# Index scores of an even and an odd head in turn on the two partition halves, and the index weights ahead of a rotation

### What does this kernel compute?

```python
def _index_scores(qi, ki, wi):
    s = jnp.einsum('bqhd,bld->bqhl', qi, ki).astype(jnp.float32) * (IDX_DIM ** -0.5)
    return jnp.einsum('bqhl,bqh->bql', jax.nn.relu(s), wi.astype(jnp.float32))

def _select(scores, qpos, topk):
    keypos = jnp.arange(scores.shape[-1])
    allowed = keypos[None, :] <= qpos[:, None]
    scores = jnp.where(allowed[None], scores, -jnp.inf)
    _, sel = lax.top_k(scores, topk)
    valid = sel <= qpos[None, :, None]
    return sel, valid
```

### What does the change do?

It issues the scores by pairs of heads p = 0 to 15 instead of heads. Inside a pair the matmuls alternate: the first product of the even head, the first of the odd head, the second of the even head, and so on. Behind a pair come four k chunks instead of two. `sc_bank` gives each head of a pair its own bank: in tiles 1 to 3 (one bank a head) an even pair takes banks 2 and 3 and an odd one 0 and 1; from pair 12 on (tile 4, two banks a head) each pair takes all four. Ahead of pair 1 PE waits for `ki_e` and `wib_ready`; from pair 2 on for the relus of pair p - 2, from pair 12 on for those of pair p - 1. `GA_FILL` has 4 and 4 in place of four times 2, with its indices shifted by two everywhere. On DVE `q_rope(0)` moves behind the writing of `WIB`.

```diff
@@ -98,7 +98,7 @@
         + [(4, 0), (4, 4), (4, 1), (4, 2), (4, 3)] + [(c, r) for c in (5, 6, 7) for r in range(4)])
 ROWS = (P, P, P, P, GRP * 16)
 FILL = [(3, 3 if j % 3 < 2 and j < 33 else 2) for j in range(len(JOBS))]
-GA_FILL = (2,) * 26 + (6, 6)
+GA_FILL = (4, 4) + (2,) * 22 + (6, 6)
 STEPS = 45
 WIDE = 4 * 544
 
@@ -295,7 +295,8 @@
 
         def sc_bank(j):
 
-            return 2 - 2 * (j % 2)
+            p, odd = j // 2, j % 2
+            return 2 * odd if p >= 12 else 2 - 2 * (p % 2) + odd
 
         V1 = PB[:, 2:4, 0:RH]
         XT = [(0, 16)] + [(16 + P * j, P) for j in range(4)] + [(RP, RS)]
@@ -692,29 +693,30 @@
 
                 pe.wait_ge(qi_split, l + 1)
                 pe.wait_ge(v1_ev, l + 1)
-                j = 0
-                for r in range(1, 5):
+                for p in range(16):
+                    r = 1 + p // 4
                     c0, n = PTILES[r]
-                    for h in range(IH):
-                        if j >= 2:
-                            pe.wait_ge(sc_relu, l * 32 + j - 1)
-                            apart(pe, started)
-                        if j == 1:
-                            pe.wait_ge(ki_e, l + 1)
-                            pe.wait_ge(wib_ready, l + 1)
-                            apart(pe, started)
-                        hp = slice(ID * (h % 2), ID * (h % 2) + ID)
-                        for k0 in range(0, KW[r], 512):
-                            k1 = min(k0 + 512, KW[r])
-                            for i, (x, y) in enumerate(((QIh[h // 2], KDh), (QIl[:, h // 2], KDh), (QIh[h // 2], KDl))):
-                                mm = pe.matmul(PB[0:n, sc_bank(j) + k0 // 512, 0:k1 - k0], x[hp, c0:c0 + n], y[hp, k0:k1],
-                                               start=(i == 0), stop=(i == 2))
-                        mm.then_inc(sc_mm, 1)
-                        if j < 28:
-                            q_chunks(2)
-                        else:
-                            ga_chunks(GA_FILL[j - 28])
-                        j += 1
+                    if p == 1:
+                        pe.wait_ge(ki_e, l + 1)
+                        pe.wait_ge(wib_ready, l + 1)
+                        apart(pe, started)
+                    if p >= 2:
+                        pe.wait_ge(sc_relu, l * 32 + (2 * p - 2 if p < 12 else 2 * p))
+                        apart(pe, started)
+                    c = p % 4
+                    for k0 in range(0, KW[r], 512):
+                        k1 = min(k0 + 512, KW[r])
+                        for i, (x, y) in enumerate(((QIh[c], KDh), (QIl[:, c], KDh), (QIh[c], KDl))):
+                            for odd in range(2):
+                                hp = slice(ID * odd, ID * odd + ID)
+                                mm = pe.matmul(PB[0:n, sc_bank(2 * p + odd) + k0 // 512, 0:k1 - k0], x[hp, c0:c0 + n],
+                                               y[hp, k0:k1], start=(i == 0), stop=(i == 2))
+                                if i == 2 and k1 == KW[r]:
+                                    mm.then_inc(sc_mm, 1)
+                    if p < 14:
+                        q_chunks(4)
+                    else:
+                        ga_chunks(GA_FILL[p - 14])
 
 
                 pe.wait_ge(kv_ready, l + 1)
...
@@ -730,7 +732,7 @@
                         tr = pe.transpose(PB[0:n, 2 + t % 2, 256 + P * h:256 + P * h + P], VT[:, h, c0:c0 + n],
                                           ident[:, :])
                     tr.then_inc(kv_t, 1)
-                    ga_chunks(GA_FILL[4 + t])
+                    ga_chunks(GA_FILL[2 + t])
 
 
                 pe.wait_ge(ik_in, (l + 1) * (16 * NB))
...
@@ -1266,13 +1268,14 @@
                         act.wait_ge(sc_mm, l * 32 + j + 1)
                         if j >= 2:
                             act.wait_ge(sc_acc, l * 32 + j - 1)
+                        nb = (KW[r] + 511) // 512
                         act.activation(RELU_P[j % 2][0:n, 0:KW[r]],
-                                       PB[0:n, sc_bank(j):sc_bank(j) + 2].rearrange("p b k -> p (b k)")[:, 0:KW[r]],
+                                       PB[0:n, sc_bank(j):sc_bank(j) + nb].rearrange("p b k -> p (b k)")[:, 0:KW[r]],
                                        ACT.Relu).then_inc(sc_relu, 1)
                         if j % 4 == 3 and j < 28:
                             q_evac(j // 4 + 1)
-                        if j >= 28:
-                            for u in ga_done(j - 28):
+                        if j in (29, 31):
+                            for u in ga_done((j - 29) // 2):
                                 ga_evac(u)
                         j += 1
                 for t, (c0, n) in enumerate(TILES):
...
@@ -1731,7 +1734,6 @@
                     dve.wait_ge(evac_done[s], l * PAIR_USES + slot_use(QH) + c // 2 + 2)
                     rope(Q[0:32, c, :], QCOS[:, :], QSIN[:, :], rope_swap(ROT // 2), ROPE[0:32, :])
 
-                q_rope(0)
                 dve.wait_ge(ki_e, l + 1)
                 dve.tensor_scalar(WKN[:, 1:4, ID:ID + IH], WKN[:, 1:4, ID:ID + IH], SC_WI, None, ALU.mult)
                 own.link(dve.tensor_scalar(WKN[0:16, 4, ID:ID + IH], WKN[0:16, 4, ID:ID + IH], SC_WI, None, ALU.mult))
@@ -1740,6 +1742,7 @@
                 for g in range(2):
                     e = dve.scalar_tensor_tensor(WIB[:, g, :], PB[:, 1, 0:RS], SC_WI, pick[:, g, :], ALU.mult, ALU.mult)
                 e.then_inc(wib_ready, 1)
+                q_rope(0)
 
                 j = 0
                 for r in range(1, 5):
```

More of the change, by code:

```diff
@@ L766, in _ @@
                     ik_transposes(t)
-                    ga_chunks(GA_FILL[10 + t])
+                    ga_chunks(GA_FILL[8 + t])
                     if t % 4 == 0 and t > 0:
@@ L775, in _ @@
                 mm.then_inc(ss_mm, 1)
-                ga_chunks(GA_FILL[26])
+                ga_chunks(GA_FILL[24])
                 pe.wait_ge(ss_relu, l * 5 + 5)
@@ L787, in _ @@
                 mm.then_inc(w_mm, 1)
-                ga_chunks(GA_FILL[27])
+                ga_chunks(GA_FILL[25])
                 jobs = l * len(JOBS)
@@ L1293, in _ @@
                     act.dma_start(vd, VN[0:n, t, :]).then_inc(out_v, 16)
-                    for u in ga_done(4 + t):
+                    for u in ga_done(2 + t):
                         ga_evac(u)
@@ L1313, in _ @@
                         relu_scores(t // 4 - 1)
-                    for u in ga_done(10 + t):
+                    for u in ga_done(8 + t):
                         ga_evac(u)
@@ L1320, in _ @@
                 e.then_inc(ss_relu, 1)
-                for u in ga_done(26):
+                for u in ga_done(24):
                     ga_evac(u)
@@ L1328, in _ @@
                 act.dma_start(BLK[:, :], a["c_blk"]).then_inc(blk_in, 16)
-                for u in ga_done(27):
+                for u in ga_done(25):
                     ga_evac(u)
```

### What did one profiled run look like?

One profiled execution on the slowest core, in us unless ns is written; L12 is line 12 of the kernel. 1 busy time (PEld: TensorE's weight loads), 2 busy tenths in 40 slices (PEclk: granted clock), 3 DMA queues, 4 the chain that ended last, 5 costly groups with the idle time before them and its releaser, 6 DMA issues.

```text
span 2473.9 us, 44209 instructions
## 1 busy us (share of the span) xinstructions
PE 2283.6 (92%) x17087; PEld 2121.3 (86%) x17087; DVE 1291.0 (52%) x2258; ACT 815.4 (33%) x1432; POOL 848.4 (34%) x448
## 2 busy tenths in 40 slices
PE   7998999998889999999899989999987989999995
PEld 7887888896679899999897878888765889999995
DVE  3779566653266713223686875757233664223145
ACT  3234332324322513223333433332343134223233
POOL 4322121235434333333532222222454342333340
PEclk9999999999999999999999999999999999999998
DMA  4322111137643222222432221212576231222230
GB/s 138 125 69 68 43 52 52 52 102 265 217 134 94 71 74 85 85 85 85 114 121 54 71 57 44 60 44 61 188 242 204 90 103 52 85 85 85 85 94 37
DMA packets 331207, 239.41 MB, mean 97 GB/s; under 512 B 10648, under 2 KB 310920, under 8 KB 331064
## 3 DMA queue, kind: packets, MB, share of 16 engines
q1 hardware_dynamic: 303624, 152.33, 22.0%
q0 software_dynamic: 21248, 77.07, 9.0%
q10 hardware_dynamic: 6192, 8.01, 1.0%
HBM read 232.42 MB, written 4.96 MB: 96 GB/s over the span
## 4 chain that ended last, share of the span: by engine, by line
PE 74%; DVE 10%; issue 8%; ACT 4%; POOL 2%; DMA 2%; DVEq 1%; ACTq 0%; POOLq 0%
PE PS L588 52%; PE PS L569 10%; PE PS L940 2%; PE PB L710 2%; POOL KVB L500 2%; PE PB L954 1%; PE PB L852 1%; PE PB L825 1%; DMA KVB<-in_cache_k_dram,IDXH 1%; ACT KTR L1435 1%; DVE TK L1778 1%; PE PB L1004 1%; DVE X L1667 1%; DVE top L1774 1%; PE PB L837 1%
## 5 line engine op out<-in xcount | busy, mean ns | idle before, releaser
L452 POOL TENSOR_TENSOR WL<-ST,WH 128x1024 fp32r<-128x1024 f32 x290 | 703.9, 2428 | 1397.7 <-ACT WH L1124 1397.3
L588 PE MATMUL PS<-AXh,WH 128*128 128x280 f32 x2656 | 602.3, 309 | 14.0 <-POOL WL L452 9.3
L1124 ACT CAST WH<-ST 128x1024 fp32r<-128x1024 f32 x290 | 303.4, 1047 | 856.5 <-PE PS L588 709.1
L588 PE MATMUL PS<-AXl,WH 128*128 128x280 f32 x2656 | 569.6, 296 | 0.0
L588 PE MATMUL PS<-AXh,WL 128*128 128x280 f32 x2656 | 566.4, 295 | 0.0
L588 PEld LDWEIGHTS PS<-AXh,WH 128*128 128x128 f32 x2656 | 429.1, 193 | 39.7 <-issue 23.6
L588 PEld LDWEIGHTS PS<-AXl,WH 128*128 128x128 f32 x2656 | 432.7, 193 | 0.0
L588 PEld LDWEIGHTS PS<-AXh,WL 128*128 128x128 f32 x2656 | 430.1, 193 | 0.0
L588 PE MATMUL PS<-AHh,WH 128*128 128x280 f32 x1152 | 244.0, 293 | 3.8 <-DVE AHl L2073 3.4
L588 PE MATMUL PS<-AHl,WH 128*128 128x280 f32 x1152 | 244.6, 294 | 0.0
L588 PE MATMUL PS<-AHh,WL 128*128 128x280 f32 x1152 | 242.9, 292 | 0.0
(11 more groups left out here) (288 smaller groups left out, 3262.5 us busy)
## 6 DMA issues: line engine op xcount, KB each, us to landing
ST<-in_w_in_dram SPq DMA_DIRECT2D x114, 512.0 KB, 3.8
ST<-in_w_up_dram SPq DMA_DIRECT2D x64, 512.0 KB, 4.1
ST<-in_w_down_dram SPq DMA_DIRECT2D x64, 512.0 KB, 4.1
ST<-in_w_conv_out_dram SPq DMA_DIRECT2D x16, 512.0 KB, 4.1
ST<-in_w_attn_out_dram SPq DMA_DIRECT2D x16, 512.0 KB, 4.2
ST<-in_w_o_dram SPq DMA_DIRECT2D x16, 512.0 KB, 4.1
XIN<-in_x_prompt_dram ACTq DMA_DIRECT2D x4, 512.0 KB, 8.0
o_y_dram<-NAT ACTq DMA_DIRECT2D x4, 512.0 KB, 2.6
```

The lines of the kernel that those rows point to most:

```text
L452: pool.tensor_tensor(WL[slot][:, :, :], ST[s][:, :, :], WH[slot][:, :, :].bitcast(F32), ALU.subtract).then_inc(lo_done[s], 1)
L588: mm = pe.matmul(out[:, h, 0:RH], x[:, k, :], y[:, k, RH * h:RH * h + RH], start=(k == 0 and y is hi and x is WH[slot]), stop=(k == KC - 1 ...
L1124: act.copy(WH[slot][:, :, :], ST[s][:, :, :]).then_inc(hi_done[s], 1)
```

### How fast was the old version?

| | us |
|---|---|
| median of 3 runs | 2475.42 |
| lowest and highest | 2473.84, 2480.20 |
| the profiled execution | 2475.72 |
| its span, first to last instruction | 2473.9 |
| mean granted TensorE clock | 0.962 of 2.4 GHz |

### Faster or slower?

New time over old: 0.9835, so faster.

The changed kernel takes **2437.5 us** (median of 4 runs, 2431.5 to 2439.6), the kernel before 2474.6 in the same runs. The ratio is 0.9835, 95% interval 0.9811 to 0.9859. The profiled execution took 2436.8 us, its span is 2435.0, so 38.9 less than the span of before. The forecast was 2440 with a range of 2432 to 2455. Lines behind the diff's second piece (L298) are shifted by one to three in the changed kernel: L710, L588, L452, L1755, L1767 and L1774 are now L712, L589, L453, L1758, L1770 and L1777.

What follows compares the result with a forecast made beforehand. PE paces the score stage, DVE's search what follows. Per layer PE gains 19.4 us (7.5 up to pair 2, 11.9 behind), DVE gets 1.4 back: 18.0 saved, twice 36.0; 2475.7 - 36.0 = 2439.7, forecast 2440, range 2432 to 2455.

Steps and rivals of the forecast that it cites:

- The stop: PE's 5.15 us wait for the index weights ahead of the second head's scores shrinks to 0.4, without the slow clock.
- The visits: Turns from full-height to half-height matmuls and back, halved by pairs: 0.40 us saved per pair, 0.26 in tile 4.
- The halves side by side: Score matmuls on the two partition halves overlap fully: 0.07, 0.34, 0.58, 0.76 us saved per pair in tiles 1 to 4.
- no overlap: Rival: the halves don't run together in the score stage, only visits and the stop are saved; 2451 us, chance 0.16.
- even and odd matmuls 0.1 us apart: Sign of being right: a pair's even and odd score matmuls start about 0.1 us apart.
- What DVE gives back: At the score stage's end DVE keeps 18.0 of PE's 19.4 us per layer; 1.4 is given back.
- The lag of the last pairs: Behind the last pairs, POOL's subtraction delays DVE's accumulations, which end at 154.9, with the search at 155.1.
- PE's idle time ahead of the logits still about 10: Sign of being right: PE's wait before the first attention logits, 9.81 us before, stays about 10.
- Evacuation as the bound: Rival: DVE's score-stage gaps don't shrink and POOL's subtractions block it; 15 us saved per layer, 2446, chance 0.12.
- Taking turns costs more than it hides: Rival: each change of half inside a pair drains and exposes a load; 5.3 us lost per layer, 2486, chance 0.06.

Runs made afterwards that it cites:

- the fifth experiment: The changed kernel with ACT's evacuation of GA's first unit moved from behind the last relu to behind the first copies of K and V: 2434.3 us, ratio 0.9844.

### Why was the prediction right, point by point?

- **The stop.** Forecast 0.4 us left and no lower clock; 0.49, granted clock 1.00. Right, and the experiments give the rotation's edit 4.9 to 5.2 per layer without the pairs and 4.5 to 5.7 with them. The clock is told by the runs here: a stop of 2.07 us left it high, stops of 3.60 and 5.15 us brought the lower level.
- **The visits.** 0.40 per pair saved (0.26 in tile 4), together with the stop 12.4 per layer: the kernel with both heads on one half has 87.88 - 75.48 = 12.4 at MAX8 and the same in PE's part, 12.45; in the second layer it is 12.7 and 12.8. Right, the visits alone too: by the prediction's numbers they are 4 x (0.40 + 0.40 + 0.40 + 0.26) = 5.8, measured 5.6.
- **The halves side by side.** Right in kind, and the rival "no overlap" fell. Mis-sized in one term: I made the six weight loads of a pair wait for one another, 0.107 each, and so gave the pairs 4.11 in tile 1 and 4.28 in tile 3. They took 3.84 and 4.18: the loads of the two halves overlap too, and a pair's scores cost what one head's did (0.55, 0.72 and 0.89 us to the next chunk in tiles 1, 2 and 3). The sign in the prediction was even and odd matmuls 0.1 us apart; they start 3 ns apart. PE's part became 21.4 shorter in the first layer, not 19.4.
- **What DVE gives back.** Forecast 1.4, measured 3.7 (21.4 less 17.7). The lag of the last pairs was foreseen (accumulations done by 154.9, measured 153.5, since PE was earlier). The missing term is POOL's subtraction behind GA's first cast, which falls on the maskings: 2.05, as the fifth experiment shows. I had followed POOL for Q's last unit and stopped one unit too soon. The two misses, 2.0 more on PE and 2.3 less from DVE, cancelled; 18.0 per layer was good luck to that extent. The sign "PE's idle time ahead of the logits still about 10" shows it: it was 13.45.
- **Evacuation as the bound.** I gave it 0.12 and 2446. In part it is so: MAX8 starts 4.9 us behind PE's end (70.16 less 65.31), and DVE sets the end of the stage. The experiment without rotations, where that distance is 0.5, gives its size, 4.4 per layer. But it isn't the copies out of PSUM: PE waited over 0.15 us for no relu, and the last pair's relus ended at 150.04, ahead of PE's end at 152.04. It is DVE's rotation and accumulations, which read SBUF, and POOL's subtraction on them. The rule of the Trainium skill that I had named here ("TensorEngine Tiling (Array Packing)", "PSUM Bottleneck") speaks of the copies out of PSUM as the possible bound, and the trace doesn't bear it out.
- **Taking turns costs more than it hides.** No such cost shows: from its start to the next chunk a pair of tile 3 takes 0.89 us in turn, 0.90 one head after the other, and one head alone took 0.89.

### What carries over to other kernels?

Short-contraction matmuls on different partition halves run together, weight loads included, if nothing of full height stands between them; so move such work into common blocks. The order inside made no difference here. When PE gets faster, follow the chain to the engine that reports the stage's end (here DVE), and there one unit further than the stage, since what collides next with its last operations is part of the price. And where runs of a kernel scatter by 10 us, compare a length inside the trace that repeats to 0.1 us.

### What did the runs show of the hardware?

- **TensorE takes matmuls of another half ahead of the program's order.** With the even head's three matmuls in front of the odd head's three, the odd one's first started with the even one's first. The Trainium skill says the opposite ("TensorE: Matmul & The Clock Gate", Part 3, "The mechanism": matmuls keep program order in start and end, without reordering). The rows at 118.36, the 10 ns between the first matmuls and the unchanged stage length speak for reordering between halves. That each matmul is handed on in program order and then starts as soon as its half is free would fit them, but no run shows more. The two increments of the scores' semaphore came at 119.34 and 119.39, behind the modelled ends of both heads' third matmuls (119.32 and 119.33).
- **Two float32r matmuls at a column per cycle on both halves cost the time of one**: 0.23 for 512 columns, with one half (two heads in 0.46) and with both (0.23).
- **POOL's subtraction blocks DVE until it ends, but not every operation.** Two-input operations from SBUF waited (2.82 instead of 0.77 for the maskings, 1.55 instead of 0.73 for a multiplication; both end 0.6 us behind POOL's end), MAX8 (2.08 for four, beside POOL and without) and the shuffle (0.78 and 0.77) did not. The Trainium skill's rule on the shared port pair ("SBUF — State Buffer", "SBUF: two separate sides") says that for operations with two SBUF inputs; the trace agrees.
- Elsewhere the clock dips to its lower level in short stretches whose places differ from run to run: the same 60 us of the attention stage had a granted clock of 0.94 in the profile before (270 to 330) and 1.00 in the one after (252.6 to 312.6), without an edit there. I take this for a part of the scatter; no experiment was made on it.
